# A GLA and NSA transformer block on eight cores: token rows also loaded transposed, norm roots applied late, and a reordered weight stream

## The chip, the cores and the metric

One Trainium2 chip. The program is launched on its eight cores, of which four (1, 3, 5 and 7) do the work: each owns 64 of the 256 tokens and streams every weight of the block through its own SBUF. The other four run the same instructions on row indices out of bounds, so that their weight gathers move nothing. Nothing is exchanged between cores. The metric is the time on the device of the slowest core, in microseconds (us).

## What is computed

One layer in float32, with 256 tokens of width 2048:

```python
h = rms_norm(x, g_mix)
z = h @ w_in                       # gq gk gv gr glr nq nkv ngate mgate
log_a = log_sigmoid(glr @ w_gla_gate + b_gla_gate) / 16      # rank 16
o_gla = gla_mixer(gq, gk, gv, gr, ...)   # 4 heads, chunks of 64, causal, decays
o_nsa = nsa_mixer(nq, nkv, ngate, ...)   # 16 heads, 4 kv heads: compressed,
                                         # selected and window attention
merged = sigmoid(mgate_a) * (o_gla @ w_proj_gla) + sigmoid(mgate_b) * (o_nsa @ w_proj_nsa)
x = x + merged @ w_out
h = rms_norm(x, g_ffn)
x = x + (silu(h @ w_ffn_gate) * (h @ w_ffn_up)) @ w_ffn_down
return rms_norm(x, g_final)
```

Keys and values are needed of all 256 tokens, everything else of a core's own 64. `rms_norm` divides each token's row by the root of its mean square, so the root is one factor per token.

## The kernel before, in words

**The stream.** All weights are cut into 308 blocks of 128 x 2048 float32 (1.05 MB). Three kinds are interleaved in one order, `stream_order`: 268 *own* blocks (weights that meet the core's own 64 tokens), 32 *kv* blocks (keys and values of all tokens; eight projections gk0, gk1, kc, vc, ks, kw, vs, vw of four blocks each) and 8 *cmp* blocks (the compression network). GpSimd issues one indirect gather for each block, in this order, into a ring of eight slots (`gather`, L392); a gather into a slot waits until TensorE is done with the block that held it. From block 136 on two blocks travel together (L411, 86 pairs), into seven places of two blocks, three of which are the memory that the kv work has just left. TensorE takes the blocks in the same order: so TensorE's progress frees the slots, and the slots feed TensorE.

**The steps.** After a beginning of eight own blocks the kernel goes through 32 steps, one for each kv block. Before: a step is two or three own blocks (80 in all, `own_of_step`), then its kv block, in steps 19 to 26 then a cmp block, then what `after_step` names for that step. An own block is four matmuls of 512 columns with 64 stationary columns each, two of which lie side by side in the array (`own_block`, L504; the trace shows eight instructions, since each float32 matmul is two). A kv block is done in three passes of the fp32r type for accuracy: `w_hi` and `w_lo` are the block and what it loses by rounding (ScalarE L856, then VectorE L1121, in `split`), `h_hi` and `h_lo` the same of the normed tokens, and 48 matmuls use three of the four products (L536; L528 for the values).

**The start.** x arrives with tokens on the partitions (`x_in`, the own 64; `h_tok`, all). ScalarE sums squares, `sum_over_groups("sum_in")` adds them, `root` and `reciprocal_root` give one factor per token, rows are scaled by it, and TensorE transposes them (L449 own rows, L705 all rows) with one own block after each of the eight pieces. ScalarE copies the transposed rows out times the gain as `h_hi` (L837), VectorE makes `h_lo` (L1104). Then `low_rank` (L563, 48 matmuls with 16 stationary columns) and `decay_gates` (L585, 8 matmuls that contract over 16 rows) follow, and only then step 0.

**The attention stage.** After step 31 come eight items (`nsa_scores`, `nsa_probs`, `nsa_outputs`) with 16 own blocks among them, two for each item. For one item TensorE makes scores (L663, L664), VectorE maxima, ScalarE exponentials, VectorE weights, TensorE transposes them (L673, L677), ScalarE and VectorE copy these out (`p_T` L995, `pc_T`), TensorE multiplies by the values (L685, L688), and ScalarE stores `on_T` (L998), which frees the bank pair for the item after the next. The rest (`pnsa0` on, 164 own blocks: two projections and the feed-forward network) is own blocks with few small things between.

**Slots of the order.** `needs` holds what an own block waits for beside its data; `after_unit(name)` is the step in which ScalarE and VectorE take up a unit of eight own blocks. SyncE issues all direct loads at the start in one queue, one behind the other: row indices, `x_in`, constants, `h_tok`, parameters, small weights `ws`, `w_gate`, masks, gains, `w2`.

Of the kernel before, what the change touches and what calls it, by code (L numbers as in the profile page):

```python
# [12 lines left out]

# [57 lines left out]
SB = 2048  # L71
SLOTS, MORE = 8, 6

# [4 lines left out]
def unit_table():  # L78
# [16 lines left out]
KV = {name: n for n, name in enumerate(["dec0", "dec1", "gk0", "gk1", "kc", "vc", "ks", "kw", "vs", "vw",  # L95
# [5 lines left out]
OWN_LEAD, OWN_STEPS, OWN_NSA = 8, 88, 16  # L101
CMP_BLOCKS = 2 * CMP_LEN * CMP_HIDDEN // SB
CMP_FROM = 19
# [3 lines left out]
    ["sum_in", "h_own0", "h_own1", *(f"h{i}" for i in range(KT // 2)), "glr", "ngate", "gq", "g_gla", "gla",  # L107
# [68 lines left out]
def build(nc, wstream, wpairs, x_all, x_own, rows, consts, params, wsmall, w_gate, w2, out_gains, out):  # L176
    with ExitStack() as ctx:
# [43 lines left out]
        root_junk = sb("root_junk", P, 1)  # L221
        chunk_off = sb("chunk_off", P, GF, NCH)
# [3 lines left out]
        lr_hi, lr_lo = (at(n, (P, KT, GATE_RANK), R_GLA_R + K * i, F32R) for i, n in enumerate(("lr_hi", "lr_lo")))  # L226
        x_in = at("x_in", (P, U, COL), R_GATE_A)
        r_gate = at("r_gate", (P, COL), R_GATE_A)
# [6 lines left out]
        hid_gate = sb("hid_gate", P, CMP_HIDDEN)  # L235
        glr_T = sb("glr_T", GATE_RANK, SEQ)
        hid_T = sb("hid_T", P, 2, P)
# [18 lines left out]
        w_gate_sb = at("w_gate_sb", (GATE_RANK, GLA_DK), R_KSW + 4 * K)  # L256
# [8 lines left out]
        def late(name, *shape):  # L265
# [28 lines left out]
        names = """const_landed rows_landed xres_landed pool_zeroed dve_zeroed par_landed x_landed0 x_landed1 xown_landed ws_landed gate_landed  # L294
# [4 lines left out]
            h_tok_ready h_own_staged  # L299
# [57 lines left out]
        def _(sp):  # L357

            sp.dma_start(row_index[:, :], rows).then_inc(S["rows_landed"], 16)
            sp.dma_start(x_in[:, :, :], x_own).then_inc(S["xown_landed"], 16)  # L360
# [3 lines left out]
            sp.dma_start(par[:, :], params).then_inc(S["par_landed"], 16)  # L364
# [14 lines left out]
        def _(pool):  # L379
            for s in range(SLOTS // 2):  # L380
                nc.gpsimd.memset(ring[s][:, :], 0.0).then_inc(S["pool_zeroed"], 1)
            stream_rows = wstream.rearrange("n p c -> (n p) c")

            def gather(n):

                if n < SLOTS // 2:
# [10 lines left out]
            for n in range(SLOTS):  # L397
                gather(n)
# [1117 lines left out]
```

## Time and profile before

| | |
|---|---|
| median of three runs | 881.54 us (881.31 to 886.01) |
| the profiled execution: time, span of its slowest core (7) | 882.5 us, 880.7 us |
| working cores 1, 3, 5, 7 | 878.5 to 880.7 us, mean granted clock 0.992 to 0.995 |
| TensorE busy (PE) | 771.7 us, 88% of the span |
| weight blocks: bytes, packets' share of the 16 DMA engines | 322.98 MB, 90.8% |
| SyncE's direct transfers | 5.14 MB, 1.9% |
| VectorE, ScalarE, GpSimd busy | 195.5, 142.1, 236.6 us |
| chain that ended last | PE 59%, DMA 34% |

Times in the rows are microseconds from the start of the span unless marked ns. "DMA share" is the mean busy share of the core's 16 DMA engines. PEclk is the clock that TensorE was granted, as a part of 2.4 GHz: 1.00 is 2.4 GHz, 0.50 is 1.2 GHz. An idle time in brackets is that of the engine ahead of the instruction, with what ended it. An average over the span hides that this kernel has stages with different limits, so the rows are to be read by stage.

### The profile page before, as it was taken

Reading aid. Unit: us, or ns where it says so; the run is one execution under the profiler, and the core shown is the slowest. Engines: PE = TensorE matmul, PEld = TensorE weight load, DVE = VectorE, ACT = ScalarE, POOL = GpSimd, SP = SyncE. Lnnn points to the kernel's source line nnn. Section 1 sums busy time; section 2 is a strip of 40 time slices with the busy share of each in tenths; the row PEclk is TensorE's granted clock in tenths of the full one; section 3 lists DMA queues with packets and bytes.
Section 4 is the critical chain, followed back from the end, with each engine's and each line's share of the span. In section 5 each row is a group of like instructions: output and inputs, shape, how many; then the busy total and the mean of one; then the engine's idle time right before and its main releaser. Section 6 shows DMA issues by size and latency. Waiting matters only on the chain.

```text
span 880.7 us, 9592 instructions; the slowest of 8 cores (795.1 to 880.7 us)
## 1 busy us (share of the span) xinstructions
PE 771.7 (88%) x4196; PEld 396.3 (45%) x4196; DVE 195.5 (22%) x292; ACT 142.1 (16%) x217; POOL 236.6 (27%) x234
## 2 busy tenths in 40 slices
PE   0999999999999999999889999877778777877775
PEld 0367766676777666656444433222222222422221
DVE  5346523322334122232243110000000000000001
ACT  4342422211211122221222100100000000000000
POOL 7314333323233433332310222122121212121200
PEclk9989999999999999999999999999999999999999
DMA  8988999987769999998997899999999999999994
GB/s 271 423 340 295 353 340 338 352 319 298 283 230 349 346 399 395 408 397 331 383 431 280 292 431 430 432 428 431 432 430 430 431 431 431 431 429 426 431 431 191
DMA packets 33780, 328.73 MB, mean 373 GB/s; under 512 B 4021, under 2 KB 4149, under 8 KB 5066
## 3 DMA queue, kind: packets, MB, share of 16 engines
q0 software_dynamic: 31968, 322.98, 90.8%
q1 hardware_dynamic: 1770, 5.14, 1.9%
q8 instruction: 33, 0.54, 0.2%
q14 instruction: 9, 0.07, 0.0%
HBM read 327.58 MB, written 0.52 MB: 373 GB/s over the span
## 4 chain that ended last, share of the span: by engine, by line
PE 59%; DMA 34%; DVE 2%; ACT 2%; issue 1%; SPq 0%; DVEq 0%; POOLq 0%; ACTq 0%
DMA double<-wpairs,row_index 33%; PE bank L504 29%; PE bank L536 16%; PE bank L528 5%; PE bank L551 2%; PE bank L625 2%; DMA h_tok<-x_all 1%; PE bank L688 1%; ACT p_sc L988 1%; PE bank L663 1%; PE bank L449 1%; PE bank L563 1%; PE bank L705 1%; DVE p_sc L1329 1%; DVE nmax L1332 1%
## 5 line engine op out<-in xcount | busy, mean ns | idle before, releaser
L392 POOL DMA_INDIRECT ring<-wstream,row_index x136 | 143.2, 1053 | 276.2 <-PE bank L536 114.9
L504 PE MATMUL bank<-double,f_T 128*64 128x512 f32 (+1 forms) x768 | 162.2, 563 | 45.8 <-DMA double<-wpairs,row_index 45.8
L411 POOL DMA_INDIRECT double<-wpairs,row_index x86 | 85.0, 989 | 328.5 <-PE bank L504 316.3
L504 PE MATMUL bank<-ring,h_own_T 128*64 128x512 f32 x576 | 134.9, 612 | 0.0
L1121 DVE TENSOR_TENSOR w_lo<-ring,w_hi 128x1024 fp32r<-128x1024 f32 x64 | 78.0, 1225 | 231.9 <-ACT w_hi L856 231.9
L504 PEld LDWEIGHTS bank<-double,f_T 128*64 128x64 f32 x768 | 53.5, 136 | 150.1 <-issue 89.3
L536 PE MATMUL bank<-h_hi,w_hi 128*128 128x256 f32 x384 | 111.1, 289 | 0.0
L856 ACT ACTIVATE w_hi<-ring 128x1024 fp32r<-128x1024 f32 x64 | 67.3, 1059 | 270.7 <-PE bank L536 171.1
L536 PE MATMUL bank<-h_lo,w_hi 128*128 128x256 f32 x384 | 108.6, 283 | 0.0
L536 PE MATMUL bank<-h_hi,w_lo 128*128 128x256 f32 x384 | 108.5, 283 | 0.0
L504 PE MATMUL bank<-double,act_T 128*64 128x512 f32 x352 | 80.6, 599 | 26.0 <-DMA double<-wpairs,row_index 25.8
L536 PEld LDWEIGHTS bank<-h_hi,w_hi 128*128 128x128 f32 x384 | 73.4, 191 | 19.6 <-issue 19.6
L536 PEld LDWEIGHTS bank<-h_hi,w_lo 128*128 128x128 f32 x384 | 73.6, 192 | 0.0
L536 PEld LDWEIGHTS bank<-h_lo,w_hi 128*128 128x128 f32 x384 | 73.5, 192 | 0.0
L504 PEld LDWEIGHTS bank<-ring,h_own_T 128*64 128x64 f32 x576 | 39.3, 140 | 72.8 <-issue 70.7
L504 PEld LDWEIGHTS bank<-double,act_T 128*64 128x64 f32 x352 | 23.4, 136 | 82.3 <-DMA double<-wpairs,row_index 43.0
L1024 ACT ACTIVATE ffn_gate<-bank,rs 128x512 f32<-128x512 f32 (+1 forms) x6 | 3.9, 654 | 179.0 <-PE bank L504 179.0
L504 PE MATMUL bank<-ring,u_T 128*64 128x512 f32 x128 | 28.7, 592 | 0.0
L504 PE MATMUL bank<-double,on_T 128*64 128x512 f32 x128 | 27.9, 593 | 0.6 <-ACT on_T L998 0.6
L504 PE MATMUL bank<-double,m_T 128*64 128x512 f32 x128 | 28.1, 594 | 0.0
L1064 DVE TENSOR_SCALAR ms<-bank 128x1 f32<-128x1 f32 x3 | 2.0, 654 | 108.9 <-PE bank L456 108.9
L528 PE MATMUL bank<-w_hi,h_hi 128*128 128x512 f32 x64 | 25.9, 404 | 0.0
(178 smaller groups left out, 544.7 us busy)
## 6 DMA issues: line engine op xcount, KB each, us to landing
ring<-wstream,row_index POOLq DMA_INDIRECT x136
h_tok<-x_all SPq DMA_DIRECT2D x2, 1024.0 KB, 10.8
double<-wpairs,row_index POOLq DMA_INDIRECT x86, 29.5
x_in<-x_own SPq DMA_DIRECT2D x1, 512.0 KB, 5.8
ws<-wsmall SPq DMA_DIRECT2D x1, 512.0 KB, 18.6
x_res<-x_own SPq DMA_DIRECT2D x1, 512.0 KB
out<-y SPq DMA_DIRECT2D x2, 256.0 KB, 2.1
const_rest<-consts SPq DMA_DIRECT2D x1, 406.0 KB, 21.6
```

Of the source, the lines that this page charges most:

```text
L392: nc.gpsimd.indirect_dma_start(ring[n % SLOTS][:, :], None, stream_rows, bass.IndirectOffsetOnAxis(ap=row_index[:, 0:1], axis=0), element_ ...
L411: nc.gpsimd.indirect_dma_start(double[d][:, :], None, pair_rows, bass.IndirectOffsetOnAxis(ap=row_index[:, 0:1], axis=0), element_offset=m ...
L449: end = nc.tensor.transpose(bank[:, i * P:(i + 1) * P], st[:, i * P:(i + 1) * P], ident[:, :])
L504: end = nc.tensor.matmul(acc_of(name)[j * T:(j + 1) * T, 0:width], stationary(name, k, j), w[:, i * width:(i + 1) * width], start=k == 0 a ...
L528: end = nc.tensor.matmul(pair[t][:, :], h[:, k, rows], w[half][:, cols], start=k == 0 and m == 0, stop=k == KT - 1 and m == 2)
L536: end = nc.tensor.matmul(o, w[half][:, cols], h[:, k, :], start=k == 0 and f % 2 == 0 and m == 0, stop=k == KT - 1 and f % 2 == 1 and m == 2)
L551: end = nc.tensor.matmul(bank[n * HALF:n * HALF + NC4, 0:CMP_HIDDEN], flat[n][:, l, :, :].rearrange("p h j -> p (h j)"), w[:, (4 * n + i) ...
L563: end = nc.tensor.matmul(bank[0:GATE_RANK, 0:SEQ], w[:, k, :], h[:, k, :], start=k == 0 and m == 0, stop=k == KT - 1 and m == 2)
L625: end = nc.tensor.matmul(bank[:, i * SEQ:(i + 1) * SEQ], h_tok[:, t, k * P:(k + 1) * P], attn[:, t, :], start=t == 0, stop=t == NT - 1)
L663: nc.tensor.matmul(pair[0][:, :], q, ksw_T[:, :, g, :], start=True, stop=True)
L856: nc.scalar.activation(w_hi[half][:, :], part, ACT.Copy).then_inc(S["hi_ready"], 1)
L1121: nc.vector.tensor_tensor(w_lo[half][:, :], part, f32(w_hi[half][:, :]), ALU.subtract).then_inc(S["lo_ready"], 1)
```

## The change

- x also comes in transposed from memory: `x_rows` (four parts of 0.5 MB, into `x_T`, which lies where `h_lo` will be) and `own_rows` (0.5 MB, straight into `h_own_T`). The transposes L449 and L705 of the start, and the scaling of rows ahead of them, are gone. `h_hi` and `h_lo` are made from `x_T`, a quarter in each of the steps 0 to 3, and hold x times the gain *without* the root.
- The root of each token is applied to results instead: in ScalarE's copies and sigmoids by their scale; for keys by a row of roots on all partitions (`rs_b`), made by two matmuls of `ones` with a diagonal (`root_row`); for values by column; for GLA on `attn` (its `h_tok` is no longer scaled).
- There are no own blocks ahead of step 0 (`OWN_LEAD` 0). A step is its kv block *first*, then two or three own blocks. 86 own blocks lie in the steps and 18 in the attention stage (before: 8 ahead, 80, 16).
- Sum of squares, roots, low rank and decays hang behind steps 1 to 4. `low_rank` uses the float32 `ws` with 32 stationary columns in four column groups of the array, 32 matmuls where there were 48. `w_gate` is padded from 16 to 128 rows (0.07 to 0.52 MB), and so are the 8 matmuls of `decay_gates`; their results go to the transpose banks.
- Keys are stored by VectorE alone (`store_keys`), where ScalarE took half.
- In the attention stage one own block goes ahead of the first scores, one behind them, and then for each item one ahead of `nsa_probs` and one between `nsa_probs` and `nsa_outputs`; before, one was ahead of the scores of the next item and one behind them. `pnsa0` waits for the items it needs by head, two blocks at a time, instead of for the last two items at its first block.
- GpSimd and VectorE clear the eight ring slots in another division; gather 0 needs one memset of VectorE only, gather 1 waits until the second quarter of `x_T` has landed, and the memsets of GpSimd lie between its gathers.
- The singles of the stream are 130 and the pairs 89; the three places left by the kv work come free three own blocks before the steps end.

```diff
-OWN_LEAD, OWN_STEPS, OWN_NSA = 8, 88, 16
+OWN_LEAD, OWN_STEPS = 0, 86
+NSA_LEAD, NSA_EACH = 1, 2
-CMP_FROM = 19
+CMP_FROM = 20
@@ stream_order
-        order += [("own", o) for o in own_of_step(s)] + [("kv", s)]
+        order += [("kv", s)] + [("own", o) for o in own_of_step(s)]
@@ sync
+            sp.dma_start(par[:, :], params).then_inc(S["par_landed"], 16)
+            for c in range(4):
+                sp.dma_start(x_T[:, 4 * c:4 * c + 4, :], x_rows[c]).then_inc(S[f"xT_landed{c}"], 16)
+            sp.dma_start(h_own_T[:, :, :], own_rows).then_inc(S["own_T_landed"], 16)
             sp.dma_start(x_in[:, :, :], x_own).then_inc(S["xown_landed"], 16)
@@ gpsimd
             for n in range(SLOTS):
+                if n == 1:
+                    pool.wait_ge(S["xT_landed1"], 16)
                 gather(n)
+                if n in (1, 4, 5):
+                    zero(POOL_ZEROES[(1, 4, 5).index(n) + 1])
@@ tensor: kv_block
+                if s < KV_BLOCKS:
+                    pe.wait_ge(S["h_lo_ready"], s + 1)
@@ tensor: low_rank
-                pe.wait_ge(S["lr_lo_ready"], 1)
+                pe.wait_ge(S["ws_landed"], 16)
+                pe.wait_ge(S["h_lo_ready"], KV_BLOCKS)
                 bank = take_tp("glr")
                 for k in range(KT):
-                    for m, (w, h) in enumerate(((lr_hi, h_hi), (lr_hi, h_lo), (lr_lo, h_hi))):
-                        end = nc.tensor.matmul(bank[0:GATE_RANK, 0:SEQ], w[:, k, :], h[:, k, :], ...)
+                    rows = slice(k % 4 * Q, (k % 4 + 1) * Q)
+                    for h in (h_hi, h_lo):
+                        end = nc.tensor.matmul(bank[rows, 0:SEQ], ws[:, k, 0:Q], f32(h[:, k, :]), ...)
@@ tensor: order
-            pe.wait_ge(S["h_own_staged"], 1)
-            for u in range(U):
-                transpose_rows(f"h_own{u}", staged[:, u, :])
-            pe.wait_ge(S["h_tok_ready"], NT)
-            for i in range(KT // 2):
...
-                own_block(i)
-            wait_h_all()
-            low_rank()
-            decay_gates()
-            after_step = {1: branch_gates, 4: gq_transposed, 6: head_gains, 11: gla_scores,
+            after_step = {1: own_sum, 2: root_row_and_low_rank, 3: decay_gates(0, 1), 4: decays_and_branches,
+                          5: gq_transposed, 6: head_gains, 12: gla_scores,
...
             for s in range(STEPS):
+                kv_block(s)
                 for o in own_of_step(s):
                     own_block(o)
-                kv_block(s)
...
+            own_blocks(NSA_LEAD)
             nsa_scores(0)
+            own_blocks(NSA_LEAD)
             for i in range(ITEMS):
-                o = OWN_STEPS + OWN_NSA // ITEMS * i
-                own_block(o)
                 if i + 1 < ITEMS:
                     nsa_scores(i + 1)
-                own_block(o + 1)
+                own_blocks(NSA_EACH // 2)
                 nsa_probs(i)
+                own_blocks(NSA_EACH - NSA_EACH // 2)
                 nsa_outputs(i)
@@ scalar
             for s in range(STEPS):
+                if s < KV_BLOCKS:
+                    upper_parts(s)
                 split(s)
+                if s == 1:
+                    squares()
+                if s == 2:
+                    roots_in()
@@ vector
             for s in range(STEPS):
+                if s < KV_BLOCKS:
+                    lower_parts(s)
                 split(s)
                 if s == 0:
-                    decay_gates()
+                    own_gains()
+                if s == 2:
+                    roots_in()
+                if s == 3:
+                    low_rank()
+                if s == 4:
+                    for n in (0, 1):
+                        decay_gates(n)
+                    store_keys("gk0", gk_T)
+                if s == 5:
+                    for n in (2, 3):
+                        decay_gates(n)
+                    negated_decays()
```

`upper_parts(c)` is four ScalarE copies with scale from `x_T` to `h_hi` (128x256 each), `lower_parts(c)` four VectorE instructions to `h_lo`; `own_gains` is one multiply of `h_own_T` by the gains; `roots_in` waits for the sums of squares and makes the factors; VectorE's `low_rank` copies the root row and then the low rank times the roots.

## Rows read from the trace of the kernel before

**Rows 1.** Stretches of the slowest core: busy time by engine, PEclk, DMA share, GB/s.

```profile
0.00:54.60 54.60, 33.69 (x172) 17.49 (x174) 24.37 (x38) 20.27 (x30) 24.34 (x28) 0.99 0.96 362
54.60:427.00 372.40, 372.00 (x2316) 249.12 (x2316) 124.08 (x140) 90.61 (x100) 126.26 (x119) 0.99 0.89 338
427.00:494.00 67.00, 57.37 (x280) 27.21 (x280) 25.15 (x75) 18.79 (x66) 11.88 (x12) 1.00 0.88 344
494.00:538.00 44.00, 43.71 (x206) 16.17 (x208) 4.96 (x7) 0.04 (x1) 10.89 (x12) 1.00 0.96 402
538.00:871.00 333.00, 261.28 (x1212) 85.04 (x1210) 14.75 (x26) 11.52 (x19) 63.26 (x64) 1.00 1.00 426
```

**Rows 2.** The chain that ended last: start, length, what.

```profile
44.05 5.74 PE bank L563 x48
50.28 4.31 PE bank L585 x16
54.59 6.33 PE bank L504 x16
60.93 5.94 PE bank L536 x48
66.87 5.30 PE bank L504 x24
...
346.06 1.87 PE bank L551 x16
...
870.39 3.68 PE bank L504 x16
```

**Rows 3.** Timeline of the attention stage: start, length, instruction, idle before.

```profile
427.58 1.10 PE L663 MATMUL bank<-ksw_T,q_T 128*128 128x512 f32 x2 [0.98 <-DVE vsw L1069]
...
439.98 1.13 PE L663 MATMUL bank<-ksw_T,q_T 128*128 128x512 f32 x2
...
441.17 1.94 PE L504 MATMUL bank<-ring,og_T 128*64 128x512 f32 x8
...
443.04 0.66 PE L673 MATMUL bank<-const_first,p_sc 128*128 128x128 f32 x4
...
444.80 0.48 PE L685 MATMUL bank<-pc_T,v_cmp 15*128 15x128 f32 x2 [1.00 <-ACT p_T L995]
...
446.30 1.94 PE L504 MATMUL bank<-ring,og_T 128*64 128x512 f32 x8
...
494.29 6.23 PE L504 MATMUL bank<-double,on_T 128*64 128x512 f32 x28 [0.57 <-ACT on_T L998]
```

**Rows 4.** Timeline of the start: gather 0, high and low parts, first split.

```profile
7.95 1.13 POOL L392 DMA_INDIRECT ring<-wstream,row_index  x1 [0.18 <-POOL ring L381]
...
24.10 0.84 ACT L837 ACTIVATE h_hi<-bank,par 128x256 fp32r<-128x256 f32 x2 [2.05 <-PE bank L705]
...
24.98 0.88 DVE L1104 SCALAR_TENSOR_TENSOR h_lo<-bank,par,h_hi 128x256 fp32r<-128x256 f32 x2 [1.43 <-ACT h_hi L837]
...
46.42 2.01 ACT L856 ACTIVATE w_hi<-ring 128x1024 fp32r<-128x1024 f32 x2 [3.38 <-DMA ring<-wstream,row_index]
...
50.16 2.34 DVE L1121 TENSOR_TENSOR w_lo<-ring,w_hi 128x1024 fp32r<-128x1024 f32 x2
```

**Rows 5.** Short stretches of the start, columns as in rows 1.

```profile
8.00:16.00 8.00, 0.56 (x2) 0.50 (x2) 1.43 (x1) 2.98 (x5) 6.38 (x7) 1.00 0.98 298
...
20.00:50.00 30.00, 28.81 (x152) 13.81 (x152) 10.86 (x23) 12.34 (x21) 7.91 (x8) 1.00 1.01 422
...
55.00:60.00 5.00, 5.00 (x14) 1.43 (x12) 3.58 (x5) 1.27 (x1) 0.99 (x1) 0.50 0.45 188
```

**Rows 6.** SyncE's transfers of the first 40 us: count, KB each, us from issue to landing.

```profile
x_in<-x_own SPq DMA_DIRECT2D x1, 512.0 KB, 5.8
ws<-wsmall SPq DMA_DIRECT2D x1, 512.0 KB, 18.6
...
par<-params SPq DMA_DIRECT2D x1, 52.0 KB, 15.3
```

More of the change, by code:

```diff
@@ L14 @@
+import itertools
 from contextlib import ExitStack
@@ L557, in low_rank, with root_row @@
             def low_rank():
-                pe.wait_ge(S["lr_lo_ready"], 1)
+                pe.wait_ge(S["ws_landed"], 16)
+                pe.wait_ge(S["h_lo_ready"], KV_BLOCKS)
                 bank = take_tp("glr")
                 for k in range(KT):
-                    for m, (w, h) in enumerate(((lr_hi, h_hi), (lr_hi, h_lo), (lr_lo, h_hi))):
-                        end = nc.tensor.matmul(bank[0:GATE_RANK, 0:SEQ], w[:, k, :], h[:, k, :],
-                                               start=k == 0 and m == 0, stop=k == KT - 1 and m == 2)
+                    rows = slice(k % 4 * Q, (k % 4 + 1) * Q)
+                    for h in (h_hi, h_lo):
+                        end = nc.tensor.matmul(bank[rows, 0:SEQ], ws[:, k, 0:Q], f32(h[:, k, :]),
+                                               start=k < 4 and h is h_hi, stop=k >= KT - 4 and h is h_lo)
+                end.then_inc(S["tp_ready"], 1)
+            def root_row():
+                pe.wait_ge(S["ones_ready"], 1)
+                pe.wait_ge(S["diag_ready"], 1)
+                bank = take_tp("roots")
+                for t in range(NT):
+                    end = nc.tensor.matmul(bank[:, t * P:(t + 1) * P], ones[:, :], diag[:, t, :], start=True, stop=True)
                 end.then_inc(S["tp_ready"], 1)
@@ L831, in _, with upper_parts @@
-            act.wait_ge(S["par_landed"], 16)
-            for i in range(KT // 2):
-                name = f"h{i}"
-                wait_tp(act, name)
-                for kk in range(2):
-                    k = 2 * i + kk
-                    end = nc.scalar.activation(h_hi[:, k, :], tp_bank(name)[:, kk * SEQ:(kk + 1) * SEQ], ACT.Copy,
+            act.wait_ge(S["par_landed"], 16)
+            nc.scalar.activation(root_junk[:, :], par[:, 0:1], ACT.Square)
+            def upper_parts(c):
+                act.wait_ge(S[f"xT_landed{c}"], 16)
+                for k in range(4 * c, 4 * c + 4):
+                    end = nc.scalar.activation(h_hi[:, k, :], x_T[:, k, :], ACT.Copy,
@@ L1112, in _, with lower_parts @@
-            wait_tp(dve, "glr")
-            nc.vector.tensor_copy(glr_T[:, :], tp_bank("glr")[0:GATE_RANK, 0:SEQ]).then_inc(tp_stored("glr")[0], 1)
+            for s in DVE_ZEROES:
+                zero(s)
+            dve.wait_ge(S["par_landed"], 16)
+            def lower_parts(c):
+                dve.wait_ge(S["h_hi_ready"], c + 1)
+                for k in range(4 * c, 4 * c + 4):
+                    ins = nc.vector.scalar_tensor_tensor(h_lo[:, k, :], x_T[:, k, :], par[:, C_GMIX + k:C_GMIX + k + 1],
+                                                         f32(h_hi[:, k, :]), ALU.mult, ALU.subtract)
+                ins.then_inc(S["h_lo_ready"], 1)
```

339 lines of the change are left out of this document (175 added, 164 removed).

## The prediction

> **What bounds the kernel now.** I read the stretches first, cut where the chain changes its nature [rows 1]. From 538 us to the last block the DMA engines are full (share 1.00, 426 GB/s) and TensorE works 261 of 333 us: this stage ends when its bytes are in, and TensorE's speed there is worth nothing. From 494 to 538 TensorE has no idle time and eats up the blocks that lie ready, while the DMA runs at 402 GB/s, 0.96 busy. Between 54.6 and 427 us TensorE is busy 372.0 of 372.4 us and the DMA moves only 338 GB/s: TensorE frees ring slots too slowly, and its work is the bound. In the attention stage (427 to 494) both have gaps: TensorE works 57.4 of 67 us, the DMA moves 344 GB/s, since the 14 places are full. Up to 54.6 us the DMA is at 0.96 and TensorE works 34 us, of which little is yet the long work.
>
> So the lever is this: the blocks after `pnsa0` are the same 164 before and after, seven places of two blocks are full when it starts, and from there on only bytes count. Whatever `pnsa0` starts earlier, the end comes earlier by the same. The second view, the chain that ended last, gives the prices of TensorE's pieces: a kv block 5.94 us, three own blocks 5.30 (1.77 each), a cmp block 1.87, the low rank 5.74, the decay gates 4.31 [rows 2]. The third is the timeline of the attention stage for the length of an item, and the fourth the beginning.
>
> **The baseline.** The steps begin at 54.6 us [rows 2] with eight own blocks, low rank and decays done. They end at 426.6 (the first scores at 427.58 waited 0.98 us for the stores of vw [rows 3]). `pnsa0` starts at 494.3 [rows 3]. The steps' 372.0 us hold 32 kv blocks, 80 own blocks and the hooks. In them the first two own blocks took 6.33 us [rows 2] instead of 2 x 1.77 = 3.5, because the granted clock was at 0.50, the 1.2 GHz level, from 55 to 60 us [rows 5], after the matmuls of the low rank and the decays, which use 16 columns or 16 rows of the array. At the full clock the steps are 372.0 - 2.8 = 369.2 us.
>
> **Part 1, the beginning: when can steps 0, 1 and 2 be done?** After the change TensorE waits for data here, not for transposes. Kv block 0 needs gather 0, the first quarter of `x_T`, and its split. Gather 0 was issued at 7.95 us, behind four memsets of GpSimd [rows 4]; now it needs one memset, and I take 3.2 us. The first 0.52 MB of direct data came 5.8 us after its issue [rows 6], so the beginning is slow, and from 8 to 16 us the engines gave 298 GB/s [rows 5]. Gather 0 (1.05 MB), the parameters and two quarters of `x_T` are 2.15 MB, in at about 11 us. ScalarE's half of a split is 1.0 us, VectorE's 1.2 [rows 4], so kv block 0 starts at 13.5 and ends at 19.5 us. The two parts of `h` for a quarter cost 4 x 0.42 on ScalarE and 4 x 0.44 on VectorE [rows 4]; in step 0 they lie under the landing of gather 0, later under TensorE's 10 us a step.
>
> From here on bytes decide. The direct transfers of the start grow from 4.1 MB to 7.2 (2.1 for `x_T`, 0.5 for the own rows, 0.5 for the padded gate), and they share the engines with the gathers. In the trace before `par` had landed at 3.07 + 15.3 = 18.4 us and `ws` at 3.81 + 18.6 = 22.4 [rows 6]: 0.52 MB took 4.0 us, in which the engines moved some 1.6 MB [rows 5], so that a direct transfer with rows of 4 KB got a third beside gathers of 8 KB rows. The page "DMA: Bandwidth & Descriptors" of the Trainium skill, section Queues, rings and completion order, says that each engine takes its queues in turn; this speaks against the change, since every queue with work slows the gathers; the trace agrees with a split of that kind. Counting with a third, about 5.1 MB are in by 20 us (0.9 by 8 us, then 2.4 and 1.6), after that 0.42 MB a us [rows 5]. Kv block 1 is block 3: four blocks and 3.3 MB of direct data, 7.5 MB, 25.7 us. Kv block 2 is block 7: 8.4 + 6.5 = 14.9 MB, 43.2 us. Kv block 3 is block 11: 12.6 + 7.2 = 19.8 MB, 55 us. So kv block 1 runs from about 28 to 34, its three own blocks wait for their own data until 41, kv block 2 starts at 43.2 + 2.3 plus margins = 45.9 and ends at 51.8. Three own blocks (5.3) bring 57.1. Now the root row and the low rank: the nearest row for a float32 matmul of 256 columns is the cmp block, 8 matmuls, two side by side, in 1.87 us [rows 2], 0.47 each alone; with four side by side 32 of them are 3.7 us. If only two go side by side it is 7.5, if they cost no more than the columns suggest nothing less than 3.5; I take 3.7, since the layout is that of the cmp block with narrower groups. The root row is 0.5. That is 61.3. TensorE has two gaps of 2 to 4 us before kv blocks 1 and 2, and I add 1.5 us for matmuls at the lower clock behind them (none at best; at worst below, as a rival). Steps 0 to 2 end at 62.8 us, with kv block 3 landed; after that a step asks 3.69 blocks, 9.2 us of DMA at 422 GB/s, and TensorE takes 10.7, so that it is the bound again.
>
> The sums of squares on ScalarE (1.1 + 2 x 2 us) stand between the splits of steps 1 and 2 and wait for `h_tok`, the last large direct pieces, about 36 us by the same count; the split of step 2 waits for its block until 43 anyway, so this costs nothing unless `h_tok` lands after 38. The roots' round trip between VectorE and ScalarE (some 4 us) lies under kv block 2 and its own blocks. VectorE's whole keys (8 instructions more of 0.7 us) lie under 5.9 us of kv work; VectorE is busy 124 of 372 us [rows 1]. All these I price at nothing; with the cover gone each would be 1 to 5 us, once.
>
> **Part 2, the steps.** Of the 369.2 us, 3 kv blocks are done (3 x 5.94 = 17.8), and of the 86 own blocks 8 are, which leaves 78 where before there were 80 (2 x 1.77 = 3.5 less). The decay gates come in: 8 matmuls of 0.47 us, 3.7 us (4.31 in the row, partly at the lower clock [rows 2]). 369.2 - 17.8 - 3.5 + 3.7 = 351.6. The steps end at 62.8 + 351.6 = 414.4 us, with 86 own blocks done, where before they ended at 426.6 with 88.
>
> **Part 3, the attention stage.** An item was 8.19 us: scores 1.19 (439.98 to 441.17), own 1.87, transposes 0.76 and then 1.00 idle for the copy of `p_T`, outputs 1.50 (444.80 to 446.30), own 1.87 [rows 3]. Now the second own block lies between transposes and outputs and covers that 1.00. But the scores of item i+2 follow at once on the outputs of item i, and they need its bank, which ScalarE's `on_T` frees: that round trip is 0.57 us where it is bare (at 494.29 [rows 3]). So 8.19 - 1.00 + 0.57 = 7.76. The rest of the chain (scores to weights 5.6 us) fits between the two. The stage: 1.87 + 1.19 + 1.87 ahead, 7.19 for item 0, six times 7.76, 6.00 for item 7, together 64.7 us, where it was 67.7 with two own blocks fewer. Bounds: nothing bare, 61; the old period kept, 68. `pnsa0` no longer waits for the last item (the 0.57 is in the 67.7). It starts at 414.4 + 64.7 = 479.1 us, where it was 494.3: 15.2 earlier.
>
> **Part 4, the end.** TensorE has used 144 blocks then in both kernels. The places can be full: from the end of the steps (block 126) on, 32 blocks have to come in within 65 us, of which 8 or more lie ready; 24 x 2.43 = 58 us. It is close, but a DMA that never rests is no loss. From there the 333 us of full DMA are the same. The span becomes 880.7 - 15.2 = 865.5, the profiled execution 867; the median of the runs lies 1 us below the profiled time, so 866.
>
> **The rivals.** *The forecast*, 861 to 871: 0.55. *A faster beginning*: the engines gave 298 GB/s from 8 to 16 us perhaps only because few gathers were open; if they reach 0.42 MB a us from 8 us on, 1.6 MB more is in by 20 us, all arrives 4 us earlier, there is no lower clock, and the attention stage has no bare round trip (4 us): 855 to 861, 0.17. *A slower beginning*: direct transfers take half the engines and not a third, `h_tok` lands late and holds ScalarE ahead of the split of step 2, or the low rank goes two side by side (3.8): 5 to 11 us, 871 to 877, 0.18. *No gain, because the DMA decides already*: the share is 0.89 between 54.6 and 427 at only 338 GB/s [rows 1], and if that were its limit, the 3.1 MB more would cost 7.2 us against 4.7 from the earlier gather, 884. Against it stands TensorE's 372.0 of 372.4 us without a wait. 0.05. *Slower than before*: the clock. With TensorE starved in the first steps the grant could stay at 1.2 GHz, as from 55 to 60 us [rows 5], and beyond step 2, where the work is the bound, a step at half clock costs 10.7 us more. One step and a half of that uses up the 15 us; two steps give 887. The page "TensorE: Matmul & The Clock Gate" of the Trainium skill, section HAM oscillation, says that a matmul loop with waits for DMA between its pieces can fall back to the lower clock each time; the rows show a fall once, without such a wait. Against the rival: behind step 2 TensorE has no gaps in which to fall. 0.05.
>
> **The numbers.** A measurement of this kernel tells 0.5%, 4.4 us, from no change. Faster by more than that (below 877) are the first three: 0.90, less a little for mishaps that I have not named, 0.87. Within it 0.08, slower 0.05. The range of 8 in 10: from the faster beginning to the slower, 858 to 876. The time is that of the likeliest, 866.
>
> **What would show it.** Kv block 0 near 13.5 us; kv block 2 near 46, waiting for its block; the end of step 2 near 63; from there no idle TensorE to the end of the steps near 414; no clock of 0.50 at the decays; an item of 7.8 us with about 0.6 idle ahead of the scores and none ahead of the outputs; `pnsa0` near 479; TensorE's last own blocks near 855 instead of 870.4 us [rows 2]. The prediction is wrong if VectorE's longer queue makes kv blocks of later steps wait, if the DMA limits the steps with cmp blocks, or if the places are not full and the DMA rests less than I think.

## The result, and the profile after

The changed kernel took 871.17 us (median of four runs, 869.58 to 882.81) where the kernel before took 883.77 in the runs beside it. The ratio is 0.9854, 95% interval 0.9822 to 0.9886: 1.5% faster, 12.6 us between the medians, where 15.2 were forecast. The profiled execution took 870.11 us with a span of 868.3 (before 882.5 and 880.7). In a part of the executions, of the kernel before as well, one core took 4 to 16 us longer than the other three; such cores are left out of the comparisons of spans below.

The stretches of the slowest core (3) of the changed kernel, cut where its stages change; columns as in rows 1:

```profile
0.00:67.00 67.00, 42.32 (x278) 30.76 (x278) 25.83 (x38) 22.64 (x34) 28.40 (x32) 0.92 0.96 366
67.00:418.00 351.00, 350.89 (x2176) 233.73 (x2174) 124.27 (x147) 86.40 (x90) 124.49 (x115) 1.00 0.88 344
418.00:482.00 64.00, 61.48 (x300) 28.25 (x298) 24.91 (x74) 20.40 (x67) 10.47 (x11) 1.00 0.99 411
...
470.00:480.00 10.00, 10.00 (x52) 4.02 (x50) 3.22 (x10) 2.74 (x9) 0.99 (x1) 1.00 0.87 311
...
482.00:525.00 43.00, 43.00 (x204) 14.58 (x202) 4.55 (x7) 0.10 (x1) 10.95 (x12) 1.00 0.99 411
525.00:858.00 333.00, 261.32 (x1212) 84.75 (x1208) 15.19 (x27) 11.49 (x19) 63.27 (x64) 1.00 1.00 427
```

The last row is the 538 to 871 row of [rows 1] again: in a stretch of the same length TensorE works 261 us and the DMA is full. The step stage is bound by TensorE as before. New is the attention stage, in which the DMA now moves 411 GB/s at 0.99 instead of 344 at 0.88: more blocks are freed in less time. The places still fill, but only just: within that stretch the DMA rests from 470 us on alone (0.87, the row from 470 to 480), where in the kernel before its share was 0.74 to 0.77 from 460 to 490 us. I read from this that the stage has little left to give before its bytes bound it; no run tests that.

The chain that ended last, the same kernel and core, against [rows 2]:

```profile
24.34 23.29 DMA ring<-wstream,row_index
...
48.74 1.24 DVE w_lo L1173
50.11 7.44 PE bank L554 x48
57.54 5.30 PE bank L525 x24
62.84 0.64 PE bank L594 x4
63.49 3.66 PE bank L584 x64
67.15 5.94 PE bank L554 x48
...
412.97 7.02 PE bank L525 x32
...
481.78 19.03 PE bank L525 x88
...
857.99 3.68 PE bank L525 x16
```

Read from top: the block of kv block 2 lands at 47.6 us, 23 us after its gather was issued; ScalarE and VectorE split it; kv block 2 starts at 50.1 and takes 7.44 us, its three own blocks 5.30, the root row 0.64, the low rank 3.66. Step 3 begins at 67.15. The steps end at 418.3 (412.97 and three own blocks), 8.3 us earlier than before and with two own blocks fewer done. `pnsa0` starts at 481.7 and the last own blocks at 858.0, 12.6 and 12.4 us earlier. That sets the slowest core of one profile (7) against the slowest of the other (3); core by core it is 11.5 to 13.7 us at `pnsa0` and 10.1 to 14.0 at the end.

An item of the attention stage (timeline of core 3, TensorE), against [rows 3]:

```profile
453.56 1.13 PE L696 MATMUL bank<-ksw_T,q_T 128*128 128x512 f32 x2 [0.37 <-ACT on_T L1028]
...
454.74 1.94 PE L525 MATMUL bank<-double,og_T 128*64 128x512 f32 x8
456.61 0.66 PE L706 MATMUL bank<-const_first,p_sc 128*128 128x128 f32 x4
...
457.31 1.94 PE L525 MATMUL bank<-double,og_T 128*64 128x512 f32 x8
459.17 0.48 PE L718 MATMUL bank<-pc_T,v_cmp 15*128 15x128 f32 x2
...
461.11 1.12 PE L696 MATMUL bank<-ksw_T,q_T 128*128 128x512 f32 x2 [0.37 <-issue]
```

Scores, own block, transposes, own block, outputs, and the next scores 7.55 us after the first. The 1.00 ahead of the outputs is gone, and 0.37 ahead of the scores has come.

### The profile page after: what moved, and what is told of

The parts are those of the page before. It is cut to its first block, busy times and chain, and to the rows that moved or that the text cites. A ratio compares the mean times of both kernels' runs of the same rounds, so it can differ in the third digit from the quotient of the medians.

```text
span 868.3 us, 9559 instructions; the slowest of 8 cores (769.2 to 868.3 us)
## 1 busy us (share of the span) xinstructions
PE 763.3 (88%) x4176; PEld 393.6 (45%) x4176; DVE 196.9 (23%) x299; ACT 141.9 (16%) x213; POOL 237.6 (27%) x232
## 4 chain that ended last, share of the span: by engine, by line
PE 58%; DMA 37%; issue 1%; POOL 1%; DVE 1%; ACT 1%; SPq 0%; DVEq 0%; POOLq 0%; ACTq 0%
DMA double<-wpairs,row_index 33%; PE bank L525 29%; PE bank L554 15%; PE bank L546 5%; DMA ring<-wstream,row_index 3%; PE bank L658 2%; PE bank L569 2%; PE bank L721 1%; DMA x_T<-x_rows 1%; PE bank L696 1%; POOL ring L394 1%; POOL ring L407 1%; PE bank L469 1%; PE bank L706 0%; PE bank L645 0%
## 5 line engine op out<-in xcount | busy, mean ns | idle before, releaser
L407 POOL DMA_INDIRECT ring<-wstream,row_index x130 | 140.7, 1082 | 256.6 <-PE bank L554 138.7
L431 POOL DMA_INDIRECT double<-wpairs,row_index x89 | 88.1, 990 | 334.7 <-PE bank L525 319.5
L554 PE MATMUL bank<-h_hi,w_hi 128*128 128x256 f32 x384 | 114.1, 297 | 24.7 <-DVE w_lo L1173 24.7
L525 PE MATMUL bank<-ring,h_own_T 128*64 128x512 f32 x576 | 129.6, 597 | 0.0
L554 PE MATMUL bank<-h_lo,w_hi 128*128 128x256 f32 x384 | 111.2, 290 | 0.0
L554 PEld LDWEIGHTS bank<-h_hi,w_hi 128*128 128x128 f32 x384 | 76.3, 199 | 32.9 <-issue 32.8
L554 PEld LDWEIGHTS bank<-h_lo,w_hi 128*128 128x128 f32 x384 | 76.3, 199 | 0.1
L554 PEld LDWEIGHTS bank<-h_hi,w_lo 128*128 128x128 f32 x384 | 76.3, 199 | 0.0
L525 PE MATMUL bank<-double,og_T 128*64 128x512 f32 x112 | 27.1, 605 | 0.0
L1460 DVE SCALAR_TENSOR_TENSOR ffn_gate<-bank,rs,ffn_gate 128x512 f32<-128x512 f32 (+1 forms) x6 | 4.2, 706 | 95.5 <-ACT ffn_gate L1056 95.5
## 6 DMA issues: line engine op xcount, KB each, us to landing
double<-wpairs,row_index POOLq DMA_INDIRECT x89, 29.5
```

The lines of the kernel that those rows point to most:

```text
L407: nc.gpsimd.indirect_dma_start(ring[n % SLOTS][:, :], None, stream_rows, bass.IndirectOffsetOnAxis(ap=row_index[:, 0:1], axis=0), element_ ...
L431: nc.gpsimd.indirect_dma_start(double[d][:, :], None, pair_rows, bass.IndirectOffsetOnAxis(ap=row_index[:, 0:1], axis=0), element_offset=m ...
L525: end = nc.tensor.matmul(acc_of(name)[j * T:(j + 1) * T, 0:width], stationary(name, k, j), w[:, i * width:(i + 1) * width], start=k == 0 a ...
L554: end = nc.tensor.matmul(o, w[half][:, cols], h[:, k, :], start=k == 0 and f % 2 == 0 and m == 0, stop=k == KT - 1 and f % 2 == 1 and m == 2)
```

## Experiments

The table holds what all runs come to, of an undisturbed core (3; of the kernel before 7, of the additional work in the steps 5).

| run | `pnsa0` starts | last own blocks start | between | ratio of times to before |
|---|---|---|---|---|
| before | 494.3 | 870.4 | 376.1 | 1 |
| changed | 481.7 | 858.0 | 376.3 | 0.9854 (0.9822 to 0.9886) |
| changed, again | 482.1 | 857.3 | 375.2 | 0.9912 (0.9883 to 0.9942) |
| old item order | 486.6 | 861.6 | 375.0 | 1.0053 (1.0033 to 1.0074) |
| before, new item order | 488.1 | 863.1 | 375.0 | 0.9943 (0.9903 to 0.9984) |
| 3.1 MB more in the steps | 481.5 | 856.6 | 375.1 | 0.9840 (0.9750 to 0.9929) |
| more work in the steps | 498.3 | 873.5 | 375.2 | 1.0037 (0.9993 to 1.0080) |
| more work in the tail | 480.7 | 857.8 | 377.1 | 0.9844 (0.9753 to 0.9934) |
| fillers in the gaps | 479.3 | 857.2 | 377.9 | 0.9798 (0.9683 to 0.9912) |
| chain one step later | 483.5 | 859.3 | 375.8 | 0.9913 (0.9884 to 0.9943) |
| the same, direct loads held back | 473.2 | 848.9 | 375.7 | 0.9802 (0.9769 to 0.9835) |
| the same, fillers | 473.8 | 849.0 | 375.2 | 0.9746 (0.9670 to 0.9823) |
| lean beginning | 478.2 | 853.3 | 375.1 | 0.9862 (0.9776 to 0.9949) |
| lean beginning, fillers | 478.3 | 854.8 | 376.5 | 0.9893 (0.9797 to 0.9988) |

The times are of the slowest core, and the late core weighs on them, most on the old item order (in its profile all four cores have spans of 872 to 873 us, but core 1 has 881 to 886 in four of its six executions). Each ratio is to the runs of before that stood beside it. The columns in the middle are the sharper measure, and they too differ by 1 to 2 us from core to core and from profile to profile. The fourth column is the finding: whatever is done before it, 375 to 378 us lie between `pnsa0` and the last own blocks.

**The changed kernel again**, as the base of its group.

> The changed kernel once more, beside which the others of this group are read. Both theories: span near 868 us, 12 us below the kernel before.

As expected for the cores without a late end: spans of 867.5 to 868.6 us, `pnsa0` at 482.1 on core 3, 0.4 us from the first profile. Kv block 2 differs: it took 8.1 to 8.5 us on all four cores, where the first profile had 7.4 to 7.5 on three and 5.98 on core 5.

**The item in its old order**, and **the kernel before with the new order**.

```diff
-                if i + 1 < ITEMS:
-                    nsa_scores(i + 1)
                 own_blocks(NSA_EACH // 2)
-                nsa_probs(i)
+                if i + 1 < ITEMS:
+                    nsa_scores(i + 1)
                 own_blocks(NSA_EACH - NSA_EACH // 2)
+                nsa_probs(i)
                 nsa_outputs(i)
```

> The changed kernel with the item of the attention stage in its old order: one own block ahead of the next scores, one behind them, none between the transposes and the outputs. Theory (the interleave is worth its exposed copy, and what pnsa0 gains reaches the end one for one): an item goes back from 7.56 to 8.19 us, eight of them 5 us, pnsa0 near 486.8 instead of 481.8 us and the span near 873. The beginning then is worth the other 7 us of the 12. Rival (the DMA, with fewer places free, is the limit of the stage already): pnsa0 moves, the end doesn't, span 868 to 869.

> The kernel before with one part of the change alone: in the attention stage the own block that was ahead of the next scores goes between the transposes and the outputs. Theory (the interleave is worth the same on either beginning): an item takes 7.56 us, pnsa0 starts 4 to 5 us earlier than 494, near 489.5, and the span is near 876. Rival (part of the gain needs the two own blocks that the change moved into this stage): less than 3 us.

Taken back, the order makes `pnsa0` 4.9 us later on core 3 (486.6) and the last blocks 3.6; on the other cores it is 5.0 to 6.8 and 5.1 to 7.2 us, so the end follows and the rival falls. The timeline of the old order shows the idle time back ahead of the outputs:

```profile
462.33 0.48 PE L718 MATMUL bank<-pc_T,v_cmp 15*128 15x128 f32 x2 [0.99 <-ACT p_T L1025]
```

On the old beginning the new order makes `pnsa0` 5.1 us earlier on core 3 (its own 493.2 before) and the last blocks 5.0 (868.1), on cores 5 and 7 `pnsa0` 4.8 and 5.6, but on core 1 only 2.1, since that core came to the stage 3.8 us later. The stage itself, from the first scores to `pnsa0`, takes 62.4 us on all four cores where core 7 of before took 66.7 (the others 68.3, with a lower clock in the first item): 4.3 us, with items of 7.55 as the theory has them. So the item order is worth 4 to 5 us with either beginning.

The other 7.7 us are not all the beginning's, as the first of these texts took them to be. The steps end 8.3 us earlier, but two own blocks (3.5 us) now lie behind that point and not ahead of it: that leaves 4.8 for the beginning and the steps. The remaining 2.8 us are idle time of the old attention stage that is gone in the changed kernel with either item order: 0.98 ahead of the first scores, 0.57 ahead of `pnsa0` [rows 3], and 1.2 of the 2.19 ahead of the first item's outputs (kernel before, core 7):

```profile
436.62 0.48 PE L685 MATMUL bank<-pc_T,v_cmp 15*128 15x128 f32 x2 [2.19 <-ACT p_T L995]
```

No run takes these three away one by one; they are read from the two timelines.

**3.1 MB more in the steps.**

```diff
+            for i in range(12):
+                sp.wait_ge(S["block_done"], 24 + 7 * i)
+                sp.wait_ge(S["w2_landed"], 16 * (i + 1))
+                sp.dma_start(w2_sb[:, :, :, :], w2).then_inc(S["w2_landed"], 16)
```

> The changed kernel with 3.1 MB more of direct transfers between 75 and 310 us: the compression weights (0.26 MB) are loaded twelve more times over themselves, one load for each seven blocks done. Forecast's theory (TensorE's work is the bound of the steps): end within 1 us of the changed kernel's 868 us span. Rival (the DMA decides already in the steps): 3.1 MB at 0.42 MB a us, 7 us more, span near 875.

From 70 to 310 us, first the changed kernel, then this one (core 3; columns as in rows 1):

```profile
70.00:310.00 240.00, 239.89 (x1598) 167.25 (x1598) 95.99 (x109) 60.96 (x58) 81.47 (x75) 1.00 0.84 321
```

```profile
70.00:310.00 240.00, 239.89 (x1598) 167.12 (x1596) 96.01 (x109) 60.96 (x58) 81.47 (x75) 1.00 0.87 333
```

The bytes are there (12 GB/s more over 240 us), TensorE's busy time is the same, and on core 3 the end doesn't move (856.6 and 858.0); on the four cores the last blocks start at 856.6 to 859.6, where the two profiles of the changed kernel have 855.1 to 858.3, against 7 us of the rival. A mean DMA share of 0.84 was no sign of a limit. The bytes lay ahead of 310 us; from 310 to 380 us the share is 1.00 at 401 to 405 GB/s, and that the DMA doesn't bind there is shown by TensorE alone, which is busy in all of the 70 us.

**More work for TensorE, in the steps and in the tail.** The edit is the same but for its condition, which in the tail has `o >= OWN.index(("pnsa0", 0))` in place of `o < OWN_STEPS`; the repeated products are overwritten, so nothing of the result changes.

```diff
+                if b == 0 and not down and o < OWN_STEPS:
+                    for i in range(2 * groups):
+                        nc.tensor.matmul(acc_of(name)[i % groups * T:(i % groups + 1) * T, 0:width],
+                                         stationary(name, 0, i % groups), w[...], start=True, stop=True)
```

> The changed kernel with 9.7 us more work for TensorE inside the steps: at the first own block of each of the eleven units that begin there the two matmuls of the first row tile run twice more, and their result is overwritten (4 float32 matmuls of 512 columns, two side by side, 0.88 us a unit). Theory (TensorE bound, and pnsa0's start reaches the end one for one): pnsa0 and the end 9 to 10 us later, span near 878. Rival (the DMA rests less and takes a part of it up): the end moves by less than 6 us.

> The same additional work behind the start of pnsa0, in all units but the two of the down projection (18 units, 0.7 to 0.9 us each, 15 us in all). Theory (only bytes count there): the end within 1 us of the changed kernel's, TensorE's waits for blocks 15 us less. Rival (the places free late, so TensorE's pace there counts too): 3 us or more later, the five units before 525 us, where TensorE has no waits, above all.

I had counted the work at half: four such matmuls are an own block's and take 1.77 us, not 0.88, so eleven units have up to 19.5 us (the idle cores' spans grew from 770 to 788 us). In the steps `pnsa0` came 16 to 18 us later, depending on the core of the changed kernel one sets it against, and the last blocks 15 to 18: nearly all of it, one for one. In the tail the same kind of work, more of it (the idle cores' spans grew from 770 to 796 us, 26 us), moves hardly anything:

```profile
525.00:858.00 333.00, 282.64 (x1334) 97.03 (x1332) 15.46 (x27) 11.49 (x19) 64.25 (x65) 1.00 1.00 427
```

TensorE is busy 21 us longer than in the changed kernel's row of this stretch, and the DMA row is the same. The last blocks start at 857.8 to 858.7 us on the four cores, and from `pnsa0` to them it is 376.8 to 377.1 us, 1 to 2 more than without the work. That pair is the whole model: a microsecond ahead of `pnsa0` is one at the end, twenty-six behind it are at most two.

**Fillers in the gaps of the beginning.**

```diff
+                if s < 3:
+                    pe.wait_ge(S["h_hi_ready"], 1)
+                    for _ in range((60, 28, 22)[s]):
+                        nc.tensor.matmul(tp[1][:, 0:SEQ], h_hi[:, 0, 0:P], h_hi[:, 0, :], start=True, stop=True)
```

> The changed kernel with matmuls that nobody reads (fp32r, 256 columns) in TensorE's gaps ahead of kv blocks 0, 1 and 2: 60, 28 and 22. They keep the engine at work while it waits. Theory (the lower clock costs only what lies behind the last wait for bytes): kv block 2 takes 5.9 us instead of 7.4, kv blocks 0 and 1 are shorter too but wait for the same landings, and the end comes 1.5 us earlier, span near 867. Rival (the clock is the main cost of the beginning): 4 us or more earlier. Second rival (the fillers delay kv block 2): no gain or a loss.

First the changed kernel, then this one, core 5, from 32 to 40 us (kv block 1):

```profile
32.00:36.00 4.00, 0.96 (x4) 0.99 (x5) 2.33 (x2) 3.33 (x5) 0.00 (x0) 0.58 1.01 422
36.00:40.00 4.00, 4.00 (x23) 4.00 (x22) 0.03 (x1) 2.85 (x3) 0.00 (x0) 0.57 1.02 425
```

```profile
32.00:36.00 4.00, 3.85 (x33) 3.67 (x32) 1.39 (x2) 2.66 (x3) 0.00 (x0) 1.00 1.01 426
36.00:40.00 4.00, 4.00 (x28) 2.81 (x29) 0.00 (x0) 1.07 (x3) 0.82 (x1) 1.00 1.01 422
```

The granted clock is 0.58 of 2.4 GHz, most of it at the 1.2 GHz level, behind a gap of 5.1 us on this core, and 1.00 with the gap filled. `pnsa0` came 1.0 us (core 5, 480.3 to 479.3) to 2.4 us (core 3) earlier, and the spans 0.2 to 1.0 us shorter than in the first profile. The first theory holds in the main: kv block 1 is 2 us shorter (5.9 against 7.9 on core 5) and TensorE then waits for bytes again, but kv block 2's landing came 1 us earlier as well (46.6 to 46.7 us against 47.6). Kv block 2 takes 5.99 us on all four cores. The last blocks came 0.3 to 1.0 us earlier on cores 1, 3 and 5, at the edge of what two profiles of one kernel differ by.

**The chain of roots one step later, and the direct loads held back.** The first run moves roots, low rank and decays by one step on all engines and the sums of squares by two (ScalarE takes them up behind the split of step 3, TensorE adds them behind kv block 3); the second adds the line with `landed7` alone.

```diff
-            after_step = {1: own_sum, 2: root_row_and_low_rank, 3: decay_gates(0, 1), 4: decays_and_branches, ...
+            after_step = {3: root_row_and_low_rank, 4: decay_gates(0, 1), 5: decays_and_branches, ...
...
             sp.dma_start(h_own_T[:, :, :], own_rows).then_inc(S["own_T_landed"], 16)
+            sp.wait_ge(S["landed7"], 16)
             sp.dma_start(x_in[:, :, :], x_own).then_inc(S["xown_landed"], 16)
```

> The changed kernel with sums of squares, roots, low rank and decays all one step later; the direct transfers stay as they are. Theory (the bytes set when kv block 2 can start, and the chain of roots is hidden): kv block 2 starts near 50 us as in the changed kernel, the low rank moves behind step 3, the end stays within 1 us of the changed kernel's. Rival (the squares on ScalarE, which wait for the tokens until 38 us, hold back the split of step 2): kv block 2 starts 3 us or more earlier and the end follows.

> As the run with the chain one step later, and SyncE holds back all direct transfers behind the own rows (4.4 MB) until weight block 7, that is kv block 2, has landed. Theory (the beginning is bound by bytes, and these 4.4 MB are ahead of kv block 2 only by their place in the queue): block 7 lands near 37 us instead of 47.6, kv block 2 starts near 40, the end comes 7 to 11 us earlier than the changed kernel's, span 857 to 861. Rival (the roots arrive too late for step 3 and hold TensorE there): the gain is eaten by a wait ahead of the root row of 5 us or more, span 863 to 868.

The move alone brings nothing (`pnsa0` 483.5 against 481.7 to 482.1, 482.1 to 482.5 on the other cores; kv block 2 at 49.8 on core 5 where it was 50.1; the last blocks at 857.8 to 859.3 on the four cores, where the changed kernel has 855.1 to 858.3). The hold makes `pnsa0` start at 473.2 and the last blocks at 848.9, 9 us earlier than the changed kernel's and 9 to 10 earlier than with the move alone, which differs by that one line. The ratio is 0.9802 to the kernel before, against 0.9912 of the changed kernel beside the same runs of before. The chain of its core 3:

```profile
4.01 11.14 DMA ring<-wstream,row_index
15.29 1.06 ACT w_hi L901
...
17.75 8.71 PE bank L555 x48
26.46 3.58 PE bank L526 x16
30.04 5.95 PE bank L555 x48
```

Kv block 1 starts at 30.0 where it was 33.9. Its core 5 split kv block 2's data at 34.25 us, where the changed kernel's core 5 waited for them until 47.6. The 4.4 MB of direct data were ahead of that block only by their place in the queue. On core 3 TensorE has no gap any more until the root row at 63.6 us, which waits 1.4 us for the roots: ScalarE waited until 58.6 us for the second half of the tokens, and roots and diagonal follow it.

**The same with fillers ahead of kv block 0.**

> As the run that holds back direct transfers until block 7 with the chain one step later, and 48 matmuls that nobody reads ahead of kv block 0, from 9 us on. In that run TensorE has no gap behind kv block 0, and kv block 0 takes 8.7 us at the lower clock. Theory (there the clock's loss isn't hidden): kv block 0 takes 5.9 us and the end comes 2 to 3 us earlier, span near 857. Rival (the gain is lost at the next wait, for the roots): under 1 us.

```profile
17.83 5.98 PE bank L560 x48
23.81 3.58 PE bank L526 x16
27.39 5.95 PE bank L560 x48
...
39.89 22.84 DMA ring<-wstream,row_index
...
64.22 0.68 PE bank L600 x4
```

Kv block 0 takes 5.98 us instead of 8.71 and kv block 1 starts 2.6 us earlier, but the root row starts at 64.2 and `pnsa0` at 473.8, no earlier than without. The rival holds: the next wait takes it all (the second half of the tokens landed at 59.2 us). This is the clock's loss measured by itself: 2.7 us for one kv block, and nothing at the end. PEclk reads 1.00 for this first kv block in both runs; the lower level shows in its matmuls, which start 0.21 us apart instead of 0.12, as they do where PEclk reads 0.50. On core 5 the fillers didn't do it: kv block 0 took 7.47 us there.

**The lean beginning**, without and with fillers. Besides these lines both runs have the chain one step later.

```diff
             for c in range(4):
                 sp.dma_start(x_T[:, 4 * c:4 * c + 4, :], x_rows[c]).then_inc(S[f"xT_landed{c}"], 16)
-            sp.dma_start(h_own_T[:, :, :], own_rows).then_inc(S["own_T_landed"], 16)
+                if c == 0:
+                    sp.wait_ge(S["landed0"], 16)
+                if c == 1:
+                    sp.dma_start(h_own_T[:, :, :], own_rows).then_inc(S["own_T_landed"], 16)
+            sp.wait_ge(S["landed5"], 16)
...
-                if n == 1:
-                    pool.wait_ge(S["xT_landed1"], 16)
                 gather(n)
```

> As the run that holds back direct transfers until block 7 with the chain one step later, but the first quarter of the transposed tokens alone goes beside gather 0, the second and the own rows after block 0 has landed, then the other two quarters, the rest after block 5; gather 1 doesn't wait for a quarter. Theory (bytes ahead of gather 0 set its landing): block 0 lands near 11 us instead of 15.8, kv block 0 starts near 13.5, and the end comes 3 to 5 us earlier than in that run, span near 855. Rival (the beginning of the DMA is slow whatever is queued): block 0 lands after 14 us and the gain is under 2 us. Second rival (the roots are late now): TensorE waits ahead of the root row for what it won.

> Both: the lean beginning with 24 matmuls that nobody reads ahead of kv block 0. If both theories hold, span near 853; if the roots bind, no earlier than the better of the two runs.

The chain of the lean run's core 3:

```profile
4.20 7.12 DMA ring<-wstream,row_index
...
11.71 12.84 DMA h_own_T<-own_rows
24.57 1.23 DVE h_own_T L1153
25.85 6.01 PE bank L527 x16
31.86 5.96 PE bank L556 x48
...
38.60 16.36 DMA ring<-wstream,row_index
54.98 1.06 ACT w_hi L902
...
57.44 7.48 PE bank L556 x48
```

Gather 0 landed at 11.3 us, as the first theory has it (11.1 to 12.0 on the cores of the two lean runs, 15.3 to 16.8 on those of all runs with four quarters beside it). But the gain was lost twice, and not where the second rival looked: the own rows, which now come 12.8 us after their issue against many open gathers, hold the own blocks of step 0 until 25.8, and kv block 3 waits for its data until 55.0. I put the second wait down to the direct loads, which follow block 5 here and not block 7; no run has that alone. Against the best run the lean one is 5 us behind. With fillers it is the same. The second rival falls, since there is no idle time ahead of the root row. The order of the bytes decides who waits for them.

## Why the prediction was right, and where it was off

The time forecast was 866, the measured 871.2, inside 858 to 876. Against the runs of before beside it the gain was 12.6 us where 15.2 were worked out. The parts erred by 4.4, -0.4 and -1.3 us, so that `pnsa0` came 2.6 us late where the beginning alone would have made it 4.4: the nearness of the total owes something to luck. The rest of the 5 us is the level of that day: the kernel before took 883.8 us beside it and not 881.5.

*What bounds the kernel.* Shown: `pnsa0` and the end move together, with 375 to 378 us between them, in all fourteen profiles; 3.1 MB more in the steps cost at most 1 to 2 us where 7 were due if the DMA decided, work in them costs nearly all of itself, 26 us of work in the tail at most 2.

*Part 1, the beginning,* is the term that was mis-sized: step 2 ended at 67.15 us instead of 62.8. Gather 0 was issued at 4.0 us and not at 3.2 (it waited for the row indices) and landed at 16.2 and not at 11. I had let 2.15 MB be ahead of its end, the two first quarters of `x_T` among them; by the rates of the trace 3.8 MB were in at 16.2. By 4 us SyncE had issued all four quarters and the own rows, and they share the engines with gather 0 in the way that I had counted for later blocks, but not for this one; the lean run, with one quarter beside it, had it at 11.3. So kv block 0 started at 18.7 instead of 13.5. Of that the wait ahead of kv block 2 would have hidden all, but the blocks behind came late as well, block 3 at 31.5 instead of 25.7 and block 7, kv block 2, at 47.6 instead of 43.2. The rate explains the smaller part of these 4.4 us: 14.4 MB were in at 43.2 us, 0.5 less than counted (408 GB/s from 20 us on, not 422), which is 1.2 us. The larger part is that 16.3 MB were in when block 7 landed, where I had let 14.9 be ahead of its end: I counted the blocks one behind the other, but gathers 8 to 10 had been issued at 27.3 to 30.8 us and share the engines with it. How much each of them had in by then is not shown. The direct transfers landed like this (count, KB, us to landing):

```profile
x_T<-x_rows SPq DMA_DIRECT2D x4, 512.0 KB, 9.2
h_tok<-x_all SPq DMA_DIRECT2D x2, 1024.0 KB, 29.1
h_own_T<-own_rows SPq DMA_DIRECT2D x1, 512.0 KB, 16.6
...
ws<-wsmall SPq DMA_DIRECT2D x1, 512.0 KB, 35.2
```

`ws` was in at 42.6 and the tokens at 38.0, 3 and 2 us later than the same count gives (39.7 and 36). The squares held nothing back: ScalarE had been idle for 6.0 us when block 7 landed, and the run with the chain one step later is no faster. The allowance of 1.5 us for the lower clock had the right order: kv block 2 took 7.44 us on core 3, 5.98 on core 5 and 8.1 to 8.5 in the second profile, where 5.94 is the full clock, and the fillers brought 1.0 to 2.4 us at `pnsa0`. The low rank and root row took 4.3 us (3.66 and 0.64; 4.2 forecast); two column groups side by side would have made the low rank 7.5, so four do run side by side.

*Part 2, the steps:* 67.15 to 418.3 are 351.2 us, forecast 351.6. There was no clock below 1.00 at the decays, and TensorE was busy 350.89 of 351.

*Part 3, the attention stage:* 63.4 us, forecast 64.7. The bare round trip behind the outputs was 0.37 us and not 0.57 (I had taken the price of another instruction's wait, at 494.29 [rows 3]); the item is 7.55 us, not 7.76.

*Part 4:* 12.4 us arrived at the end of the 12.6 at `pnsa0`.

*The rivals.* 871.2 lies on the border of the forecast's own 861 to 871 and the slower beginning's 871 to 877. The beginning was slower, but by none of the three causes that this rival names: the direct transfers came later and not earlier than with a third of the engines, the squares held nothing back, and the low rank ran four side by side. What it lacked is the order: direct quarters beside gather 0 and later gathers beside block 7. The faster one didn't come. "No gain" falls by the 3.1 MB and by TensorE's 350.89 of 351 us. The lower clock of the last rival came behind gaps ahead of kv blocks 1 and 2, but was gone within 8 us each time, and from 56 us on it was 1.00 through the steps, as the argument against this rival had it.

The page "DMA: Bandwidth & Descriptors" of the Trainium skill, section Queues, rings and completion order, has each engine take the queues that have work in turn. The trace agrees: gather 0 landed at 15.3 to 16.8 us with 2.6 MB of direct transfers issued in the other queue by 4.4 us and at 11.1 to 12.0 with 0.5 MB, and the run that keeps direct loads out of the other queue until block 7 has landed gave 9 us more.

## What to carry to other kernels

Where a kernel ends in a stage bound by bytes with its buffers full, find the instruction with which that stage begins; its start is the number to work on as long as the buffers are full there, and two control runs (work added ahead of it, work added behind) show whether it is so. At a start where everything is loaded at once, list by need what each queue holds, and let a loader wait for the landing of what is needed first; one such wait was worth 9 us here. Count the share of concurrent queues for the very first transfer too, and the gathers that are issued before a block has landed as well as those ahead of it.

## What the runs showed of the hardware that I had not expected

- The granted clock of the changed kernel fell to the 1.2 GHz level ahead of or within kv blocks 1 and 2, behind gaps of TensorE of 2.0 to 5.1 us (0.50 to 0.66 over 2 us), and not behind the one of 1.5 us on core 5. With 28 and 22 small matmuls that nobody reads in those gaps it stayed at 1.00 on all four cores. A kv block at the lower level for most of its length took 7.4 to 8.7 us instead of 5.95. The kernel before has it once more than its rows show: on cores 1, 3 and 5 the clock was 0.57 to 0.70 from 436 to 440 us, behind the 2.2 us of idle time ahead of the first item's outputs, and on core 7 it was 1.00.
- In a part of the executions one core ends 4 to 16 us late, though its `pnsa0` is on time, and this is so of the kernel before too (core 7 once 893.5 us beside 880.6 to 881.2). In the profile of the lean beginning with fillers it is core 7: its engines moved 428 GB/s until 800 us like the others', and then the last pair landed 44.1 us after its issue and not 29.5:

```profile
791.12 29.53 DMA double<-wpairs,row_index
...
820.69 3.68 PE bank L527 x16
...
825.15 44.10 DMA double<-wpairs,row_index
...
869.29 3.68 PE bank L527 x16
```

```profile
855.00:870.00 15.00, 12.85 (x52) 3.81 (x50) 0.00 (x0) 0.00 (x0) 0.00 (x0) 0.89 0.06 24
```

The mean busy share of the 16 engines was 0.06 from 855 us until the landing, which is what one of sixteen gives: one engine was still at work when the others had done (its transfers lie one behind the other in the trace). The same 0.06 stands in the two other profiles with such a landing (the kernel before with the new item order, 865 to 875 us; direct loads held back with fillers, 850 to 855). Why that engine is late stays open.
